# Expert outputs summed on chip by 0/1 products, in a two-layer model with a mixture of experts

### Which function is being tuned?

```python
def hierarchical_moe(h, ...):              # h: 512 x 1024
    lg = t32 @ w_rg + b_rg                 # 4 groups, the best one is taken
    gate_g = softmax(lg)[argmax]
    le_sel = (t32 @ w_re + b_re)[group]    # 8 experts of that group
    top_p, top_i = lax.top_k(softmax(le_sel), 2)
    wts = gate_g * top_p / sum(top_p)
    for e in range(32):
        a = silu(t @ w_gate[e]) * (t @ w_up[e])      # 1024 -> 256
        y = y + comb[:, e:e + 1] * (a @ w_down[e])   # 256 -> 1024

for i in range(2):
    mix = mla_mixer(...) if i == 0 else multiscale_pool(...)
    xa = memory_cross_attention(qc, mem_k, mem_v)
    x = x + jnp.concatenate([mix, xa], axis=-1) @ w_o[i]
    x = x + hierarchical_moe(rmsnorm(x, g_ffn[i]), ...)
return rmsnorm(x, g_final)
```

### What does the change do?

The expert rows no longer go through DRAM. When a pair's down products are done, ScalarE writes the weighted rows as a float32r high part, VectorE the rest as a low part, and a 0/1 matrix (which slot belongs to which token, built by VectorE) multiplies both, so that the rows are added up by token in two banks; VectorE adds every bank to X. For this the router also computes each slot's token and weight by products. The turned rows are now evicted by ScalarE alone, and gate and up use one bank rather than two in turn. The output projection runs all token tiles of the first 512 columns and then of the second, and the norm, the transposes and the router's logits of each tile run among the products of the next. The pool's input projection takes its tokens tile by tile, and its weights carry the gain.

```diff
-        YS = view(T, 2 * D, 2, D)
+        YHI = over("T", 2 * D, "rows_out_hi", [P, D], F32R)
+        YLO = over("T", 3 * D, "rows_out_lo", [P, D], F32R)
+        HOT = over("T", 4 * D + 2 * FE, "slot_of_token", [P, S], F32R)
...
# GpSimd
-                def scatter(i):
-                    g, b = PAIRS * l + i, i % 2
-                    pool.wait_ge(sem("ys_act"), g + 1)
-                    pool.wait_ge(sem("ys_dve"), g + 1)
-                    pool.indirect_dma_start(
-                        out=y_dram[l], out_offset=bass.IndirectOffsetOnAxis(ap=SIDX[:, i:i + 1], axis=0),
-                        in_=YS[:, b, :], in_offset=None, bounds_check=scatter_bound, oob_is_err=False)\
...
# ScalarE, per pair
+                    for half in range(2):
+                        act.wait_ge(sem("xt_full"), 2 * g + half + 1)
+                        act.activation(XGT[:, i % 2, 4 * half:4 * half + 4, :], bank(half, 4, P), ACT.Copy)\
+                            .then_inc(sem("xgt_act"), 1)
...
-                    act.activation(YS[:, i % 2, 0:D // 2], bank(6), ACT.Copy).then_inc(sem("ys_act"), 1)
+                    wait(act, "c_full", 2 * NT * g)
+                    act.wait_ge(sem("slot_w_ready"), l + 1)
+                    for j in range(2):
+                        act.wait_ge(sem("y_full"), 2 * g + j + 1)
+                        act.activation(YHI[:, j * 512:(j + 1) * 512], bank(6 + j), ACT.Copy, scale=slot_w[:, i:i + 1])\
+                            .then_inc(sem("y_hi"), 1)
...
# VectorE, per pair
+                def slot_of_token(token):
+                    for t in range(NT):
+                        ins = dve.tensor_scalar(HOT[:, t * P:(t + 1) * P], along[:, :], token, float(S - t * P),
+                                                ALU.subtract, ALU.is_equal)
+                    return ins
...
+                    slot_of_token(slot_tok[:, i:i + 1]).then_inc(sem("hot_ready"), 1)
+                    for j in range(2):
+                        c = slice(j * 512, (j + 1) * 512)
+                        dve.wait_ge(sem("y_hi"), 2 * g + j + 1)
+                        dve.scalar_tensor_tensor(out=YLO[:, c], in0=bank(6 + j), scalar=slot_w[:, i:i + 1],
+                                                 in1=YHI[:, c].bitcast(F32), op0=ALU.mult, op1=ALU.subtract)\
+                            .then_inc(sem("y_lo"), 1)
+                def combined(i, first, last):
+                    for q in range(first, last):
+                        done = 2 * NT * (PAIRS * l + i) + q + 1
+                        part = X[:, q // 2, q % 2 * 512:(q % 2 + 1) * 512]
+                        dve.wait_ge(sem("c_full"), done)
+                        dve.tensor_tensor(part, bank(3 + 2 * (q % 2)), part, ALU.add).then_inc(sem("c_added"), 1)
...
-                for t in range(NT):
-                    dve.wait_ge(sem(f"yl_in_{t}"), 32 * (l + 1))
-                    for j in range(2):
-                        ins = dve.scalar_tensor_tensor(
-                            out=X[:, t, :], in0=YL[t][:, j, :], scalar=wtok[:, j, t:t + 1],
-                            in1=X[:, t, :], op0=ALU.mult, op1=ALU.add)
...
# TensorE, per pair
+                def combine(q):
+                    t, c = q // 2, slice(q % 2 * 512, (q % 2 + 1) * 512)
+                    for part in (YHI, YLO):
+                        ins = pe.matmul(bank(3 + 2 * (q % 2)), HOT[:, t * P:(t + 1) * P], part[:, c],
+                                        start=(part is YHI), stop=(part is YLO))
+                    return ins
+                def combine_pair(i, first, last):
+                    g = PAIRS * l + i
+                    if first == 0:
+                        pe.wait_ge(sem("hot_ready"), g + 1)
+                        pe.wait_ge(sem("y_lo"), 2 * g + 2)
+                    for q in range(first, last):
+                        wait(pe, "c_added", 2 * NT * g + q - 1)
+                        combine(q).then_inc(sem("c_full"), 1)
...
+                def pair(i):
+                    gate(i)
+                    up(i)
+                    if i + 1 < PAIRS:
+                        rows_T(i + 1)
+                    hidden_T(i)
+                    down(i)
+                    combine_pair(i, 0, 8)
...
# TensorE, output projection
+                for n in range(2 * NT):
+                    j, t = n // NT, n % NT
...
+                        for m, (a, w) in enumerate(((TOK_HI, hi), (TOK_HI, lo), (TOK_LO, hi))):
+                            at = j * KD * 512 + k * 512
+                            ins = pe.matmul(bank(2 + t), a[:, k, t * P:(t + 1) * P], w[:, at:at + 512],
+                                            start=(k == 0 and m == 0), stop=(k == KD - 1 and m == 2))
+                        if (j, t, k) == (1, 3, 3):
+                            logits(1)
+                        if (j, t, k) == (1, 3, 5):
+                            turn_rows(2)
+                    ins.then_inc(sem("o_full"), 1)
+                    if (j, t) == (1, 1):
+                        turn_rows(0)
+                    if (j, t) == (1, 2):
+                        logits(0)
+                        turn_rows(1)
+                    if (j, t) == (1, 3):
+                        logits(2)
+                turn_rows(3)
+                logits(3)
```

More of the change, by code:

```diff
@@ L208, in program @@
         ORDER = ((0, 1, 2), (1, 0, 2))
-        YL = [view(HT, 0, 2, D), view(HT, 2 * D, 2, D), view(T, 0, 2, D), view(T, 2 * D, 2, D)]
         gain = view(T, 4352, D)
         gfin = MKV[:, :]
[L213 to L231, removed]
+        LG = view(T, 0, NT, GROUPS)
+        LS = view(T, 16, NT, GROUPS)
+        EG = view(T, 32, NT, GROUPS)
+        SC = view(T, 64, NT, PER_GROUP)
+        OG = view(T, 96, NT, GROUPS)
+        LE = view(T, 128, NT, E)
+        SEL = view(T, 256, NT, PER_GROUP)
+        O1 = view(T, 288, NT, PER_GROUP)
+        O2 = view(T, 320, NT, PER_GROUP)
+        O12 = view(T, 352, NT, PER_GROUP)
+        small = view(T, 384, 64)
+        AB = T[:, 448:448 + NT * E // 2].bitcast(BF16).rearrange("p (t e) -> p t e", t=NT)
+        A12 = view(T, 512, 2 * NT, E)
+        PM = view(T, 768, 2 * NT, E)
+        POS = view(T, 1024, NT, E)
+        RH = T[:, 1152:1408].bitcast(BF16).rearrange("p (v c e) -> p v c e", v=2, c=2 * NT)
+        RW = view(T, 1408, 2 * NT, E)
+        RO = T[:, 1664:2176].bitcast(BF16).rearrange("p (c s) -> p c s", c=2 * NT)
+        RO32 = view(T, 2176, 2 * NT, P)
+        CF = view(T, 2 * D, ROUNDS * PAIRS)
         banks = [ctx.enter_context(nc.psum_tensor(f"bank{i}", [P, 512], F32)) for i in range(8)]
@@ L308, in _, with store_rows @@
                     .then_inc(sem("wr_in"), 16)
+            def store_rows(l, t):
+                sp.wait_ge(sem("xn"), TILES[2 * l + 2] + t + 1)
+                sp.dma_start(xn_dram[l][t * P:(t + 1) * P, :], XN[:, t, :]).then_inc(sem("xn_out"), 16)
+            load_router(0)
+            for l in range(2):
                 if l == 0:
@@ L331, in _ @@
-                load(l, 1, 2)
-                load(l, 2, 0)
+                    load(l, 1, 2, (0,))
+                early, late, last = ((1, 2, 0), (0, 1, 2))[l]
+                sp.wait_ge(sem("o_full"), 2 * NT * l + NT)
+                load(l, 1, early)
+                load(l, 2, 0)
+                for t in range(NT - 1):
+                    store_rows(l, t)
+                sp.wait_ge(sem("o_full"), 2 * NT * l + 2 * NT)
+                load(l, 1, late)
+                store_rows(l, NT - 1)
@@ L362, in _ @@
                                      rest[b, :, 1:, :]).then_inc(sem(f"x_weights_{l}"), 16)
-                    sp.wait_ge(sem(f"x_weights_{l}"), 16 * PAIR)
-                    sp.wait_ge(sem("y_full"), PAIRS * (l + 1))
+                    with nc.allow_non_contiguous_dma(reason="a weight of every token, only where rounds are added"):
+                        sp.dma_start(wtok_dram[l].rearrange("(c p) a -> p (c a)", p=P),
+                                     wtok[:, :, :].rearrange("p j t -> p (j t)")).then_inc(sem(f"x_weights_{l}"), 16)
+                    sp.wait_ge(sem(f"x_weights_{l}"), 16 * 3)
                     with sp.Fori(0, rounds) as r:
                         with sp.Fori(0, PAIRS) as i:
-                            sp.wait_ge(sem(f"x_pe_{l}"), sp.snap(4 * PAIRS * r + (4 * i + 1)))
+                            sp.wait_ge(sem(f"x_pe_{l}"), sp.snap(12 * PAIRS * r + (12 * i + 1)))
                             for kind, w in enumerate((w_expert_gate, w_expert_up, w_expert_down)):
@@ L495, in _ @@
                 gather_bound = pool.to_reg(S - 1)
-                scatter_bound = pool.to_reg(2 * S - 1)
+                weight_bound = pool.to_reg(2 * S - 1)
                 def gather(i):
@@ L791, in experts @@
                     rows_out(i)
+                act.wait_ge(sem("slot_pos_ready"), 2 * (l + 1))
+                rows_turned(0)
+                for i in range(PAIRS - 1):
+                    pair(i)
```

(118 more changed lines are left out.)

543 lines of the change are left out of this document (281 added, 262 removed).

### What did one profiled run look like?

The page is one execution under the profiler, slowest core; times in us unless marked ns, Lnnn a source line. Parts: engine busy times, 40 slices in busy tenths (PEclk is TensorE's granted clock), DMA queues, the critical chain, the costliest instruction groups (busy, mean ns, idle before and its releaser), DMA issues. The chain is left out here.

```text
span 1093.3 us, 12604 instructions
## 1 busy us (share of the span) xinstructions
PE 858.9 (79%) x4984; PEld 573.5 (52%) x4984; DVE 306.9 (28%) x621; ACT 244.2 (22%) x534; POOL 91.9 (8%) x181
## 2 busy tenths in 40 slices
PE   5987899998956999777770398989857999778760
PEld 3675656667824555444440287868624555444430
DVE  4133256653242111110102712722240111011015
ACT  5133145542021111110103401522111111011012
POOL 3000010000001111011002000000002111110000
PEclk9996599999986999999996599959978999999995
DMA  9400000006096999999998200330295999999945
GB/s 343 189 1 1 0 1 1 0 1 250 0 390 231 418 419 420 421 417 420 422 418 276 97 1 1 150 120 1 100 403 222 419 421 419 420 419 421 422 180 231
DMA packets 49286, 259.16 MB, mean 237 GB/s; under 512 B 13744, under 2 KB 14800, under 8 KB 23888
## 3 DMA queue, kind: packets, MB, share of 16 engines
q1 hardware_dynamic: 39792, 241.56, 54.4%
q0 software_dynamic: 9440, 16.84, 4.3%
HBM read 251.94 MB, written 23.20 MB: 252 GB/s over the span
## 5 line engine op out<-in xcount | busy, mean ns | idle before, releaser
L1471 PE MATMUL bank<-WE,T 128*64 128x256 f32 x1408 | 161.6, 386 | 26.7 <-DMA WE<-in_w_expert_up_dram 13.0
L1471 PEld LDWEIGHTS bank<-WE,T 128*64 128x64 f32 x1408 | 105.9, 139 | 88.9 <-issue 30.6
L1484 PE MATMUL bank<-WE,T 128*64 128x512 f32 x352 | 80.4, 598 | 16.3 <-ACT T L776 14.7
L1073 DVE TENSOR_TENSOR T<-bank,T 128x256 f32<-128x256 f32 x32 | 13.6, 425 | 269.2 <-ACT T L769 269.2
L1471 PE MATMUL bank<-WIN,T 128*64 128x256 f32 x640 | 75.8, 393 | 16.6 <-DMA WIN<-in_w_expert_gate_dram 10.9
L1336 PE MATMUL bank<-ident,XN 128*128 128x128 f32 x144 | 31.4, 358 | 62.6 <-DVE XN L874 43.3
L1471 PEld LDWEIGHTS bank<-WIN,T 128*64 128x64 f32 x640 | 49.5, 141 | 46.4 <-issue 18.2
L769 ACT ACTIVATE T<-bank 128x256 f32<-128x256 f32 x32 | 12.3, 385 | 258.2 <-PE bank L1471 258.2
L511 POOL DMA_INDIRECT expert_rows<-T,SIDX x32 | 32.1, 1004 | 409.9 <-DVE T L1080 409.9
L1336 PEld LDWEIGHTS bank<-ident,XN 128*128 128x128 f32 x144 | 22.4, 202 | 81.5 <-DVE XN L874 45.9
L502 POOL DMA_INDIRECT HT<-xn_rows,GIDX x32 | 32.7, 1022 | 350.7 <-DVE GIDX L1060 334.5
(11 more groups left out here) (257 smaller groups left out, 1250.5 us busy)
## 6 DMA issues: line engine op xcount, KB each, us to landing
WE<-in_w_expert_gate_dram SPq DMA_DIRECT2D x44, 1024.0 KB, 22.9
WE<-in_w_expert_up_dram SPq DMA_DIRECT2D x44, 1024.0 KB, 24.0
WE<-in_w_expert_down_dram SPq DMA_DIRECT2D x44, 1024.0 KB, 24.6
WIN<-in_w_expert_gate_dram SPq DMA_DIRECT2D x20, 1024.0 KB, 25.3
WIN<-in_w_expert_up_dram SPq DMA_DIRECT2D x20, 1024.0 KB, 25.9
XN<-in_w_expert_down_dram SPq DMA_DIRECT2D x20, 1024.0 KB, 24.0
WE<-in_w_o_dram SPq DMA_DIRECT2D x2, 4096.0 KB, 30.5
xn_rows<-XN SPq DMA_DIRECT2D x8, 512.0 KB, 14.6
```

Of the source, the lines that this page charges most:

```text
L1073: dve.tensor_tensor(SG, bank(2 + i % 2)[:, FE:2 * FE], SG, ALU.mult).then_inc(sem("a_ready"), 1)
L1471: ins = pe.matmul(out_[half(e), :], XGT[:, b, k, half(e)], units[e][:, k * FE:(k + 1) * FE], start=(k == 0), stop=(k == KD - 1))
L1484: ins = pe.matmul(bank(6 + j)[half(e), :], AT[:, k, half(e)], units[e][:, k * D + j * 512:k * D + (j + 1) * 512], start=(k == 0), stop=(k ...
```

### How fast was the old version?

| what | before |
|---|---|
| time, median of 3 runs | 1095.76 us (1090.81 to 1097.23) |
| the profiled execution's own time | 1094.99 us |
| span of the profile | 1093.3 us |
| busy: PE / DVE / ACT / POOL | 858.9 / 306.9 / 244.2 / 91.9 us |
| 480 to 520 us (expert pairs, first layer): PE busy, DMA | 29.46 of 40 us, 420 GB/s |
| 400 to 440 us (expert pairs, first layer): PE busy, DMA | 38.58 of 40 us, 419 GB/s |
| first layer: last product of the output projection to first gate product | about 300 to 342.44 us |
| second layer: the same | about 784.3 to 828.03 us |
| first layer: last down product to first and last product of the pool projection | about 576.2 to 626.88 and 671.84 us |
| mean of one: ScalarE copy of a 128x512 bank (L783) | 597 ns |
| mean of one: VectorE low part, 128x512 from a bank, scaled (L932) | 751 ns |

### Did it help?

Run time went up by 11.3%.

| what | before | after |
|---|---|---|
| time, median | 1096.08 us (4 runs, 1090.81 to 1097.23) | 1218.72 us (4 runs, 1216.93 to 1220.82) |
| ratio, 95% interval | 1 | 1.113 [1.109, 1.117] |
| span of the profile | 1093.3 us | 1217.0 us |
| busy: PE / DVE / ACT / POOL | 858.9 / 306.9 / 244.2 / 91.9 us | 1026.6 / 485.5 / 284.3 / 68.7 us |
| start to first product of the output projection, first layer | 255.1 | 253.9 |

The last six rows are differences of starts and ends in the two traces, in us. They add up to the difference of the spans: +100.0 + 98.4 in the two stages of pairs, -38.6 and -23.7 behind them, -6.4 and -6.7 in front of them, -1.2 + 1.9 for the rest, +123.7 us.

What follows compares the result with a forecast made beforehand. The prediction took each pair's chain of products, evictions and additions, no longer DMA, as the bound: 1095.8 + 173 for the pairs - 80 for what goes = 1189 us, range 1160 to 1222.

Steps and rivals of the forecast that it cites:

- The pair: Each expert pair, both layers: 12.48 + 0.35 + 1.7 + 5.5 = 20 us, bound by this chain, no longer by DMA.
- The stages: The 16 expert pairs in each of two layers: (20.0 - 14.6) x 32 = +173 us.
- What the weights allowed: Pairs before: weights at 420 GB/s take 15.0 us a pair, TensorE alone 12.48, some 2.5 us to spare.
- What went: Scatter, reload and weighted sum behind the pairs: -37 us first layer, -24 second; router by tiles: -19 us.
- The way to the other side: Evictions and additions hide behind other pairs' products: 16.1 us a pair, 1064 us; chance 0.05 faster by over 1%.

### Why was the prediction right?

The main cause: the sixteen combining products of every pair, directly behind the down products, turned a stage of 14.6 us a pair, held by the arrival of weights, into one that TensorE's chain paces at 20.28 us a pair, and lengthened the two stages by 198 us, while all the rest gave back 75 us. With the combining products, the additions and TensorE's wait for the evictions taken out the kernel took 1003.87 us instead of 1218.72.

The forecast had this mechanism and the direction. It came out 30 us low, 1189 us against 1218.72, only 3 us below the upper end of its range at 1222: 25 us of the miss lie in the stages of pairs, 6 in front of them.

- **The pair.** The prediction built it as 12.48 us of TensorE as before, 0.35 for the turned rows on one engine, 1.7 for the evictions and 5.5 for eight steps paced by VectorE's additions through two banks, 20 us in all. The trace has 12.48 + 0.18 + 1.79 + 5.78 and some hundredths, 20.28 us. That 5.5 lies so near to 5.78 is in part luck: it is eight times 0.69 us, but two additions in a row take 1.29, and the turn between the two engines that it left out adds another 0.23 us to every two, so that two steps go by in 1.52. With all steps in one block between the next pair's gate and up products, which covers the evictions, a pair took 18.63 us and the kernel 1161.39. With additions of 32 columns instead of 512, a pair took 18.64 us, the stretch 4.16 instead of 5.78, and the kernel 1157.83. So both waits are shown: 1.65 us a pair went with the place that covers the evictions, 1.62 with the short additions. For the additions, the Trainium skill's "VectorE: DVE Perf Modes", section "The TRN2 errata", has a formula for a float32 addition that gives 691 ns at 512 columns; the trace agrees, with a mean of 692 ns in the kernel before and 687 after.
- **The stages.** They grew by 198 us where 173 were forecast, and this term is the one that was sized too small: 9 us because a pair took 20.28 us and not 20.0, and 16 us because the forecast had 32 equal pairs. 16 pairs of 20.28 us are 324.5 us, but the first layer's stage took 333.8 and the second's 331.6. The other 9.3 us of the first layer: the first pair took 23.96 us, its gate and up products 9.79 instead of 7.13 us (granted clock 0.72 on average from 334 to 345 us); three pairs took 0.97 us more, one of them with the combining products at 0.63 instead of 0.39 us for a while (granted clock 0.79 from 393 to 401 us); one start was late by 0.8 us; the last pair took 2 us more, because the additions that it waits for stand behind the next norm's steps on VectorE.
- **What the weights allowed.** The prediction took 15.0 us a pair as the pace of the weights and 2.5 us as TensorE's slack, the part of a pair in which it has nothing to do. In the trace before, pairs that waited for weights were 16.15 us apart, since the same queues, at 420 GB/s throughout, also carried the gathered and scattered rows; with neither under way they were 14.9 apart in the run without combining. Where the stage waited, the slack was thus 3.7 us, and the sum did not depend on it, as it used the measured 14.6 for the whole stage.
- **What went.** Behind the first layer's pairs 38.6 us went (forecast 37), at the end 23.7 (forecast 24), and in front of the pairs 13.1 instead of 19. The forecast took 10 us a layer off the stretch between the output projection's last product and the first gate product, and that stretch lost more, 11.7 and 13.1 us (42.5 to 30.8, and 43.6 to 30.5). But it put at nothing what the transposes and logits cost in their new place: the output projection, among whose products they now stand, takes 50.1 and 50.2 us from its first product to its last instead of 44.8 and 43.8. Behind it the last tile still passes alone through addition, norm, transposes and logits:

```profile
840.90 1.87 PE L1550 MATMUL bank<-WR,WE 128*128 128x36 f32 x16
...
856.54 3.60 PE L1550 MATMUL bank<-WR,WE 128*128 128x36 f32 x16 [0.87 <-DVE WE L1016]
```

```profile
850.00:860.00 10.00, 8.81 (x40) 8.46 (x40) 0.86 (x2) 1.88 (x2) 0.00 (x0) 0.50 0.99 378
```

  These are the logits of one tile in the second layer, among the projection's products, and those of the last tile, behind a stretch in which TensorE had stood still for 3.81 us; then a window around the latter (the granted clock is the third figure from the right). The clock fell to 0.50, the lower of its two levels (1.2 GHz), and the same sixteen products took 3.60 us instead of 1.87.
- **The way to the other side.** The prediction's strongest way to a faster kernel was that the combining hides among the next pair's products, at 12.48 + 3.6 = 16.1 us a pair and 1064 us. Deferred one step at a time it took 1183.37 us and 19.16 a pair, deferred in blocks of two steps 1141.44 us and 17.77 a pair, with TensorE almost without idle time in both. So that price was too low: sixteen products scattered among products of another shape cost TensorE 6.5 us (eight changes) or 5.1 us (four), not 3.6. The two agree, as an estimate, on 3.7 us for the products and 0.35 us for every change and the way back; the changes are what that price left out. The Trainium skill's "TensorEngine Tiling (Array Packing)", section "Key Properties", states: "Changing tiling mode (not just tile) drains the TensorE", and gate and up use 64 columns of the array at a time where the combining uses all 128. The two runs agree: 42 us went with half of the changes. That it is the drain, and not the loading of weights or the change from float32 to float32r at the same boundary, that takes the time is not shown.

How much of the loss is place and how much is work: the combining and its waits added 7.6 us to a pair (20.28 - 12.66). By the estimate above 3.7 of them are the products' own time, which no order takes away, and 3.9 are the price of the place, nearly the split of the forecast (3.6, and 3.9 that could hide). What its way to a faster kernel had wrong is that the place could be made free: in the best of the orders tried 2.5 us went (17.77), and four changes between kinds of product, at 0.35 us each, kept the other 1.4. The products alone, 12.66 + 3.7 = 16.4 us a pair, already exceed the 14.6 us of before.

### What carries over to other kernels?

A stage that DMA paces has as much room for new TensorE work as the difference between its two paces, and not more; here that was about 2 to 3.7 us a pair (14.6 and 16.15 less 12.48), and the new work needed at least 5.1 in every order that was tried. Products placed directly behind what they depend on also pay every eviction in full, and here the sum over two banks went at the turnaround of a bank (1.52 us for two steps), not at TensorE's pace (0.92). When such products are moved among others of a different shape, move them in blocks, and check the price of a block in the trace before counting on the product's own time.

### What did the runs show of the hardware that had not been expected?

- Changing between float32 products on 64 columns of the array and float32r products on all 128 cost about 0.35 us for a change and the way back: a step of two products cost 0.81 us of a pair alone (6.5 / 8) and 0.64 in blocks of two steps (5.1 / 8), against 0.46 back to back.
- Half of the combining products made the kernel slower, 1237.61 us against 1218.72. The granted clock in the pairs was 0.84 instead of 1.00 between 440 and 480 us; in the combining stretch TensorE then did two products at a time between waits of 0.18 to 0.55 us for additions, and the gate and up products that followed took 8.04 to 9.70 us instead of 7.13, 40 us in all.
- Two additions in a row on VectorE took 1.29 us, 0.645 each, where one alone took 0.69 (the second starts 0.61 us after the first).
